# Transposing x as it lands, with the norm applied to the transposed rows, in the first stage of a gMLP, attention and PEER trunk

### What does this kernel compute?

```python
def rmsnorm(x, g):
    y = x * lax.rsqrt(jnp.mean(x * x, axis=-1, keepdims=True) + EPS)
    return y * g

def gmlp_mixer(h, w_in, b_in, ln_g, ln_b, w_s, b_s, w_out, b_out):
    z = jax.nn.gelu(h @ w_in + b_in, approximate=False)     # 1024 -> 6144
    u, v = jnp.split(z, 2, axis=-1)
    v = layernorm(v, ln_g, ln_b)
    ... # mixes v over blocks of 128 positions
    return (u * sv) @ w_out + b_out

x = x + gmlp_mixer(rmsnorm(x, norm_mix_g[0]), ...)
x = x + peer_ffn(rmsnorm(x, norm_ffn_g[0]), ...)   # 8 heads x 16 experts for each token, gathered
x = x + swa_mixer(rmsnorm(x, norm_mix_g[1]), ...)
x = x + peer_ffn(rmsnorm(x, norm_ffn_g[1]), ...)
return rmsnorm(x, norm_out_g)
```

### What does the change do?

The load of the broadcast weights goes; the weights come as columns. TensorE transposes x itself, VectorE multiplies the transposed rows by the weight columns and then by the reciprocal root, which a product with ones has spread over all partitions. The outer block lies as 128 half rows, its sums of squares are joined by two products with ones, and VectorE writes `hT_ext` in eight operations. The outer products begin behind chunk 3 instead of 2. GpSimd's loads wait until 12 chunks are split, and the row sums of the mixing weights move from step 15 to 23.

```diff
-EXT_AFTER = 2
+EXT_AFTER = 3
+
+LOADS_AFTER = 12
...
-        x_ext, h_ext, bias_rows = within(e0, e0 + 12 * KB, ("x_ext", [P, D], F32), ("h_ext", [P, D], F32),
-                                         ("bias_rows", [2 * BIAS_ROWS, HALF], F32))
+        x_ext, h_ext, bias_rows, xT, ext_rstd, ext_ssq = within(
+            e0, e0 + 12 * KB, ("x_ext", [P, HALF], F32), ("h_ext", [P, HALF], F32),
+            ("bias_rows", [2 * BIAS_ROWS, HALF], F32), ("xT", [P, DC, P], F32),
+            ("ext_rstd", [P, EXT], F32), ("ext_ssq", [P, 1], F32))
...
             sp.dma_start(x[:], a["x_win"]).then_inc(x_in[0], DONE)
-            sp.dma_start(gain[:], a["mix0"].partition_broadcast(P)).then_inc(gain0_in, DONE)
             sp.dma_start(ident[:], a["ident"]).then_inc(ident_in, DONE)
+            sp.dma_start(gain_cols[:], a["gain_cols"]).then_inc(gain_cols_in, DONE)
+            sp.dma_start(x_ext[:], a["x_ext"]).then_inc(x_in[1], DONE)
             for n in range(CHUNKS):
-                if n == 1:
-                    sp.dma_start(x_ext[0:EXT, :], a["x_ext"]).then_inc(x_in[1], DONE)
...
             pool.memset(ones[:], 1.0).then_inc(consts_set, 1)
             pool.memset(eps[:], EPS).then_inc(consts_set, 1)
-            for to, name in ((iota, "iota"), (mask, "mask"), (sink, "sink"),
-                             (gain_cols, "gain_cols"), (q_bias, "q_bias")):
+
+            pool.wait_ge(hi_done, LOADS_AFTER)
+            for to, name in ((iota, "iota"), (mask, "mask"), (sink, "sink"), (q_bias, "q_bias")):
                 pool.dma_start(to[:], a[name]).then_inc(const_in, DONE)
             for to, name in ((ws, "ws"), (ws_ext, "ws_ext"), (bs, "bs")):
                 pool.dma_start(to[:], a[name]).then_inc(ws_in, DONE)
             pool.dma_start(ws_rows[:], a["ws_rows"]).then_inc(ws_rows_in, DONE)
-            load_gain("ffn0", 2 * HALVES)
+            pool.dma_start(gain[:], a["ffn0"].partition_broadcast(P)).then_inc(gain_in, DONE)
...
-                act.wait_ge(tr_done, half + 1)
+                act.wait_ge(xT_done, half + 1)
                 blocks = slice(half * HALF_BLOCKS, (half + 1) * HALF_BLOCKS)
-                nc.scalar.activation(hT_hi[:, blocks, :].rearrange("p c t -> p (c t)"), ps[:, half, :],
-                                     ACT.Copy).then_inc(hT_hi_done, 1)
...
+            act.wait_ge(x_in[0], DONE)
+            nc.scalar.activation(h[:, half_cut(0)], x[:, half_cut(0)], ACT.Square,
+                                 accum_out=ssq[:, N_WIN, 0:1]).then_inc(ssq_done, 1)
             norm_root(N_WIN, 1)
+            act.wait_ge(x_in[1], DONE)
+            nc.scalar.activation(h_ext[:], x_ext[:], ACT.Square, accum_out=ext_ssq[:]).then_inc(ext_ssq_done, 1)
             split_hi(0)
-            for half in range(HALVES):
-                evict_hT_hi(half)
+            evict_hT_hi(0)
             split_hi(1)
-            norm_stats(N_EXT)
-            norm_root(N_EXT, 2)
+            act.wait_ge(ext_sum_mm, 1)
+            nc.scalar.activation(ext_rstd[:], ps[:, 7, 0:EXT], ACT.Sqrt, scale=1.0 / D,
+                                 bias=eps[:]).then_inc(std_done, 1)
             nc.scalar.preload_act_table(ACT.Gelu)
-            for n in range(2, AHEAD):
-                split_hi(n)
+            split_hi(2)
+            evict_hT_hi(1)
+            split_hi(3)
             act.wait_ge(bias_rows_in, 2 * DONE)
             nc.scalar.activation(bias_hl[:], bias_rows[0:2 * BIAS_ROWS, :], ACT.Copy).then_inc(bias_hi_done, 1)
             act.wait_ge(token_sum_in, DONE)
             nc.scalar.activation(own_sum_r[:], token_sum[:, 0:OWN], ACT.Copy).then_inc(own_sum_r_done, 1)
-
-            act.wait_ge(tr_done, HALVES + 1)
-            nc.scalar.activation(hT_ext[:].rearrange("p c t -> p (c t)"), ps[:, 2, :], ACT.Copy).then_inc(hT_ext_done, 1)
...
+            def xT_gain(half):
+                dve.wait_ge(tr_done, half + 1)
+                blocks = slice(half * HALF_BLOCKS, (half + 1) * HALF_BLOCKS)
+                seq.add(nc.vector.tensor_tensor(
+                    xT[:, blocks, :], ps[:, half, :].rearrange("p (c t) -> p c t", t=P),
+                    gain_cols[:, 0, blocks].unsqueeze(2).broadcast_to([P, HALF_BLOCKS, P]), ALU.mult))
+
+            def scale_xT(half):
+
+                blocks = slice(half * HALF_BLOCKS, (half + 1) * HALF_BLOCKS)
+                nc.vector.tensor_tensor(
+                    xT[:, blocks, :], xT[:, blocks, :],
+                    ps[:, 3, 0:P].unsqueeze(1).broadcast_to([P, HALF_BLOCKS, P]), ALU.mult).then_inc(xT_done, 1)
             def evict_hT_lo(half):
                 dve.wait_ge(hT_hi_done, half + 1)
                 blocks = slice(half * HALF_BLOCKS, (half + 1) * HALF_BLOCKS)
-                nc.vector.tensor_tensor(hT_lo[:, blocks, :].rearrange("p c t -> p (c t)"), ps[:, half, :],
-                                        hT_hi[:, blocks, :].rearrange("p c t -> p (c t)").bitcast(F32),
+                nc.vector.tensor_tensor(hT_lo[:, blocks, :], xT[:, blocks, :], hT_hi[:, blocks, :].bitcast(F32),
                                         ALU.subtract).then_inc(hT_lo_done, 1)
...
-            norm_rstd(N_WIN, 1)
-            dve.wait_ge(gain0_in, DONE)
-            normalise(N_WIN, rows_in(N_WIN), h_done)
+            dve.wait_ge(x_in[0], DONE)
+            nc.vector.tensor_tensor_reduce(h[:, half_cut(1)], x[:, half_cut(1)], x[:, half_cut(1)], 1.0, 0.0, ALU.mult,
+                                           ALU.add, ssq[:, N_WIN, 1:2]).then_inc(ssq_done, 1)
+            dve.wait_ge(ssq_done, HALVES)
+            nc.vector.tensor_tensor(ssum[:, N_WIN:N_WIN + 1], ssq[:, N_WIN, 0:1], ssq[:, N_WIN, 1:2],
+                                    ALU.add).then_inc(ssum_done, 1)
+            dve.wait_ge(gain_cols_in, DONE)
+            xT_gain(0)
+            norm_rstd(N_WIN, 0)
+            dve.wait_ge(ident_in, DONE)
+            rstd_on_diagonal(N_WIN)
+            dve.wait_ge(ext_ssq_done, 1)
+            nc.vector.tensor_scalar(diag[:, 0, :], ident[:], ext_ssq[:], None, ALU.mult).then_inc(ext_diag_done, 1)
+            xT_gain(1)
+            dve.wait_ge(bcast_mm, 1)
+            seq.wait()
+            scale_xT(0)
             split_lo(0)
-            for half in range(HALVES):
-                evict_hT_lo(half)
+            evict_hT_lo(0)
             split_lo(1)
-            norm_rstd(N_EXT, 2)
-            normalise(N_EXT, rows_in(N_EXT), h_done)
-            for n in range(2, AHEAD):
-                split_lo(n)
+            scale_xT(1)
+            split_lo(2)
+            evict_hT_lo(1)
+            dve.wait_ge(std_done, N_EXT + 1)
+            nc.vector.reciprocal(ext_rstd[:], ext_rstd[:]).then_inc(rstd_done, 1)
+            split_lo(3)
+            dve.wait_ge(rstd_done, N_EXT + 1)
+            for c in range(DC):
+                at_col = c % HALF_BLOCKS * P + c // HALF_BLOCKS * EXT
+                ins = nc.vector.scalar_tensor_tensor(hT_ext[:, c, :], ps[:, 2, at_col:at_col + EXT], gain_cols[:, 0, c:c + 1],
+                                                     ext_rstd[:], ALU.mult, ALU.mult)
+            ins.then_inc(hT_ext_done, 1)
...
-                if i == 15:
+                if i == 23:
...
-            transposes(h, h_done, 0)
-            pe.wait_ge(hT_lo_done, HALVES)
+            pe.wait_ge(x_in[0], DONE)
+            for c in range(DC):
+                half, at_col = c // HALF_BLOCKS, c % HALF_BLOCKS * P
+                mm = nc.tensor.transpose(ps[:, half, at_col:at_col + P], x[:, c * P:(c + 1) * P], ident[:])
+                if at_col == HALF - P:
+                    mm.then_inc(tr_done, 1)
+            pe.wait_ge(x_in[1], DONE)
+            for c in range(HALF_BLOCKS):
+                mm = nc.tensor.transpose(ps[:, 2, c * P:(c + 1) * P], x_ext[:, c * P:(c + 1) * P], ident[:])
+            mm.then_inc(tr_done, 1)
+            pe.wait_ge(consts_set, 2)
+            pe.wait_ge(diag_rstd_done, 1)
+            nc.tensor.matmul(ps[:, 3, 0:P], ones[:].broadcast_to([P, P]), rstd_diag[:], start=True, stop=True,
+                             skip_group_check=True).then_inc(bcast_mm, 1)
+            pe.wait_ge(ext_diag_done, 1)
+            for j in range(2):
+                mm = nc.tensor.matmul(ps[:, 7, 0:EXT], ones[:].broadcast_to([P, P]), diag[:, 0, j * EXT:(j + 1) * EXT],
+                                      start=j == 0, stop=j == 1, skip_group_check=True)
+            mm.then_inc(ext_sum_mm, 1)
             for g in range(V_GROUPS):
                 bank = 4 + 2 * (g % 2)
                 if g >= 2:
@@ -1218,16 +1250,13 @@
                     pe.wait_ge(v_gelu, 2 * (g - 1))
                 for q in range(PER_GROUP):
                     n = AT_V + PER_GROUP * g + q
+                    if n < PER_GROUP and n % 2 == 0:
+                        pe.wait_ge(hT_lo_done, n // 2 + 1)
                     win_products(n, q, bank)
                     if n < EXT_AFTER:
 
                         continue
                     if n == EXT_AFTER:
```

(100 more changed lines are left out.)

### What did one profiled run look like?

One profiled execution on the slowest core, in us unless ns is written; L12 is line 12 of the kernel. 1 busy time (PEld: TensorE's weight loads), 2 busy tenths in 40 slices (PEclk: granted clock), 3 DMA queues, 4 the chain that ended last, 5 costly groups with the idle time before them and its releaser, 6 DMA issues.

```text
span 751.8 us, 6341 instructions; the slowest of 8 cores (745.0 to 751.8 us)
## 1 busy us (share of the span) xinstructions
PE 531.9 (71%) x2104; PEld 259.2 (34%) x2104; DVE 466.7 (62%) x1026; ACT 187.0 (25%) x391; POOL 187.5 (25%) x195
## 2 busy tenths in 40 slices
PE   2999999998599886866666667766666787533333
PEld 1555676776244442422222222222222353100000
DVE  2466588995865856857658567576555421875554
ACT  3454597663121130120200200102000221211001
POOL 2100000003533333333333323333331000634420
PEclk9999999999799999999999999999999996655555
DMA  8999799999999999999999999999999999999995
GB/s 249 265 328 332 262 309 316 316 338 337 336 331 340 340 333 340 341 343 331 341 329 337 347 332 335 337 329 338 340 337 334 328 330 343 280 342 346 341 344 186
DMA packets 44177, 243.67 MB, mean 324 GB/s; under 512 B 5168, under 2 KB 5600, under 8 KB 23664
## 3 DMA queue, kind: packets, MB, share of 16 engines
q0 software_dynamic: 25392, 176.54, 69.9%
q1 hardware_dynamic: 18752, 66.72, 27.2%
HBM read 243.12 MB, written 0.13 MB: 324 GB/s over the span
## 4 chain that ended last, share of the span: by engine, by line
DMA 59%; PE 25%; DVE 8%; issue 4%; ACT 1%; SPq 1%; POOL 0%; DVEq 0%; ACTq 0%
DMA uv<-experts,expert 54%; DMA raw<-stream 6%; PE ps L1190 5%; PE ps L1034 4%; PE ps L1035 3%; PE ps L1036 3%; PE ps L1065 3%; DVE w_lo L676 2%; DVE diag L855 1%; PE ps L1352 1%; DVE uv L838 1%; PE ps L1101 1%; SPq L367 1%; PE ps L1041 1%; PE ps L1196 1%
## 5 line engine op out<-in xcount | busy, mean ns | idle before, releaser
L1190 PE MATMUL ps<-uv,diag 128*128 128x512 f32 x512 | 261.2, 636 | 120.3 <-DVE diag L855 119.9
L838 DVE CUSTOM_DVE_ANT_0 uv<-uv,h_sb 128x1024 f32<-128x1024 f32 x160 | 196.0, 1225 | 149.4 <-DMA uv<-experts,expert 149.0
L405 POOL DMA_INDIRECT uv<-experts,expert x158 | 168.8, 1068 | 366.4 <-PE ps L1190 241.6
L1190 PEld LDWEIGHTS ps<-uv,diag 128*128 128x128 f32 x512 | 90.3, 194 | 275.1 <-DVE diag L855 209.2
L512 ACT ACTIVATE act_v<-dot 128x1 f32<-128x1 f32 x160 | 32.5, 203 | 420.0 <-DVE dot L838 419.6
L676 DVE TENSOR_TENSOR w_lo<-raw,w_hi 128x1024 fp32r<-128x1024 f32 x72 | 85.7, 1220 | 42.9 <-ACT w_hi L454 42.3
L454 ACT ACTIVATE w_hi<-raw 128x1024 fp32r<-128x1024 f32 x72 | 75.6, 1059 | 59.3 <-DMA raw<-stream 22.2
L1196 PE MATMUL ps<-uv,diag 128*32 128x256 f32 x256 | 34.6, 634 | 62.6 <-DVE diag L855 62.6
L855 DVE TENSOR_SCALAR diag<-ident,act_v,gate 128x128 f32<-128x128 f32 x128 | 51.0, 399 | 22.0 <-ACT act_v L512 21.5
L1034 PE MATMUL ps<-w_hi,hT_hi 128*128 128x512 f32 x96 | 41.8, 435 | 5.5 <-DVE hT_lo L703 4.3
L1035 PE MATMUL ps<-w_lo,hT_hi 128*128 128x512 f32 x96 | 38.8, 404 | 0.0
(11 more groups left out here) (216 smaller groups left out, 464.2 us busy)
## 6 DMA issues: line engine op xcount, KB each, us to landing
raw<-stream SPq DMA_DIRECT2D x124, 512.0 KB, 15.1
gb<-ln_gb POOLq DMA_DIRECT2D x8, 384.0 KB, 9.3
uv<-experts,expert POOLq DMA_INDIRECT x158, 23.4
keys<-keys POOLq DMA_DIRECT2D x2, 1024.0 KB, 17.6
ws_rows<-ws_rows POOLq DMA_DIRECT2D x1, 768.0 KB, 17.1
x_sb<-x_win SPq DMA_DIRECT2D x1, 512.0 KB, 4.2
gain<-mix SPq DMA_DIRECT2D x1, 512.0 KB, 6.5
ws<-ws POOLq DMA_DIRECT2D x1, 512.0 KB, 11.8
```

The lines of the kernel that those rows point to most:

```text
L405: pool.indirect_dma_start(uv[:, n % UV, :], None, a[f"experts{layer}"], bass.IndirectOffsetOnAxis(expert[:, s:s + 1], 0)).then_inc(uv_in[n ...
L838: nc.vector.tensor_tensor_reduce(uv[:, r, 0:D], uv[:, r, 0:D], h[:], 1.0, 0.0, ALU.mult, ALU.add, dot[:, s:s + 1]).then_inc(dot_done, 1)
L1190: mm = nc.tensor.matmul(ps[:, ACC + half, :], diag[:, at_diag, :], uv[:, r, D + half * HALF:D + (half + 1) * HALF], start=s == 0, stop=last)
```

### What were the times without the change?

| | before |
| --- | --- |
| median of the runs | 753.31 us (752.46 to 777.71) |
| the profiled execution's own time | 753.63 us |
| its span, slowest core | 751.8 us |
| spans of the 8 cores | 745.0 to 751.8 us |
| PE, DVE, ACT busy | 71%, 62%, 25% |
| DMA | 243.67 MB, mean 324 GB/s |
| load of x, issue to landing | 4.2 us |
| load of the broadcast mixer norm weights | 512 KB, 6.5 us |

### What was expected?

Bounds: a start chain of small steps behind small loads, then full TensorE, with DMA bytes limiting the gathers. Room of 5.2 us plus 1.6 for dropped weights sums to 6.8, 6.3 counted: 747.0 us, 743.5 to 751.0 in 8 of 10 cases.

### Faster or slower?

Faster: a run takes 0.66% less time than it did.

The ratio of the changed kernel to the kernel before is 0.9934, with a 95% interval of 0.9907 to 0.9961. Against 754.55 us, the median of 26 runs of the kernel before, that is 749.6 us: a gain of 5.0 us (2.9 to 7.0). The plain median of the changed kernel's 26 runs, 765.92 us, can't be set beside it: 17 of them, with one or more pairs of cores at a lower granted TensorE clock, took 764 us and more (of the 26 of the kernel before, 5 did), which the ratio leaves out, and whether the change makes them more frequent no run here settles.

The account below looks back on a forecast made before the run.

Parts of the forecast that it names:

- First product near 11.5 us and first bias at 23 to 24: Kernel start to first column group: first product 5 us earlier than 16.51 us, first bias 7 to 8 earlier than 31.43.
- That the identity held the transposes: Kernel start: transposes of h wait until 10.22 us for the identity, queued behind x and the broadcast weights.
- TensorE is full from there, so the shift arrives at the end of the stage: After the first bias: TensorE is busy 27.88 of 28 us, so the bias's gain is gained at the stage's end.
- The shift is worth only what room the transfers have, 5.2 us, plus 1.6 us for the dropped 512 KB: Whole kernel: transfer room 3.8 + 0.5 + 0.8 = 5.2 us, dropped weights 1.6; sum 6.8 us, 6.3 counted.
- Moving the other loads behind chunk 11 removes no byte; their 3.4 MB are paid later.: First stage: deferring these loads saves no bytes; their 3.4 MB are paid later, in the room this stage has.
- The other side: Middle of first stage: deferred loads meet the stream, split weights come late, costing 7 to 10 us beyond the start's saving.

### Why was the prediction right, and where a step of it missed?

The prediction was 747.0 us, 6.3 us less than 753.31, with a range of 743.5 to 751.0. The measured ratio of 0.9934 is a gain of 5.0 us (2.9 to 7.0), 749.6 us where the kernel before takes 754.55.

**The main cause of the gain is that TensorE finishes its first column group 7.2 us earlier, and this for two reasons of about equal size: GpSimd's loads, which nothing needs yet, no longer compete with the first 512 KB chunks, and x is transposed as it lands, without waiting for broadcast weights and normalised rows.** The first bias, the product that closes that group, moved from 31.1 to 23.9 us in the median core, and the same shift, 7.3 us, is found at the first gather, 150 us later. With only the loads reordered (GpSimd's loads deferred, the identity ahead of the broadcast weights, the rows still normalised before the transposes, no byte less) the first bias came at 27.9 us, 3.2 us earlier, and the kernel gained 3.1 us. With the transposed order of work, but the constants and mixing weights asked for from the first microseconds as before and the other loads from about 26 us, the first bias came at 27.6, 3.5 us earlier, and the kernel gained 2.1 us (0.5 to 3.8), or 3.5 us over the cores whose mean granted clock stayed near 0.90. The two nearly add up to the 7.2 us; the identity's earlier load is in both, so the split is not exact.

*First product near 11.5 us and first bias at 23 to 24.* The bias is right, 23.59 us on the slowest core near the usual mean clock of 0.90 and 23.9 in the median core. The first product is a little late, 12.13 us on that core and 12.6 in the median core; from 15.75 in the median core before, that is 3.2 us earlier and not 5. The rest of the shift was gained behind it: gaps of 1.1 and 0.7 us closed ahead of 23.10 and 26.09 us, and the outer block's transposes, 0.7 us, now come ahead of the first product. That the identity held the transposes was read correctly: they waited for it until 10.22 us before and start at 5.34 now.

*TensorE is full from there, so the shift arrives at the end of the stage.* Right, 7.3 us at the first gather.

*The shift is worth only what room the transfers have, 5.2 us, plus 1.6 us for the dropped 512 KB.* The sum, 6.8 us, came out near the measured gain, and the last product did come 6.8 us earlier in the median core near the usual clock. That it is made up of these two terms isn't shown: no run drops the 512 KB alone, and the run with only the loads reordered gained 3.1 us of a 3.2 us shift without a byte less. The room was indeed used up (the DMA share between 80 and 92 us went from 0.68 to 0.94). But room read from busy shares failed as an account of added bytes. Four more loads of 512 KB, 2.1 MB and worth 6.2 us at 337 GB/s, cost the kernel before 8.0 us (6.5 to 9.3), though by the shares it had 5.2 us of room; in its profile one pair of cores was served at 279 and 283 GB/s and was late, in two other executions cores 2 to 7 were. The same loads, asked for from 39 us on instead of from 20, cost the changed kernel 3.7 us (1.5 to 5.9), though its shares show little room, so that the gain over the kernel before with the same loads was 10.2 us. So that the sum came so close may in part be luck.

*"Moving the other loads behind chunk 11 removes no byte; their 3.4 MB are paid later."* This step missed: it counts the deferral as worth nothing by itself. The bytes are the same, but when they are asked for decides whether the chunks arrive. With only the loads reordered the kernel before gained 3.1 us. With the wait for 12 split chunks alone taken out of the changed kernel, the time was that of the kernel before (ratio 1.0002): chunks landed late, on one core TensorE stood idle for 3.09 us up to 31.14 us, and its granted clock was 0.50 for the 6 us that followed. The prediction did count on the stream having the queues nearly to itself, but gave the deferral no price of its own.

*The other side, that the deferred loads meet the stream and VectorE waits for them, 7 to 10 us more than the start saves, about 757 us.* It didn't come about, and its own sum doesn't come out: 7 to 10 us on top of 753.31 are 760 to 763 us. In the changed kernel ScalarE waits for chunks for 0.6 to 3.0 us in all on the six cores near the usual clock, and up to 190 us VectorE has no wait for the mixing weights, their rows or the norm's weights at all.

What stays open is how much of the gain a later TensorE start alone would take back. With TensorE held back by 6 us in the changed kernel the granted clock fell to 0.81 for the whole first mixer, and the time, 772.83 us, shows that fall and not the start. Cores that kept a mean clock near 0.90 kept 1.7 us of the gain, where such cores of the changed kernel, in its profiled execution, gained 6.8 us. That fits the cause named above, but it is a choice among cores, and of another set of runs.

### What carries over to other kernels?

At the start of a kernel, ask of each load which instruction needs it first, and issue it no earlier than the loads that are needed before it: with the same 3.4 MB asked for from 1 us on instead of from 34 us on, the changed kernel had no gain left. When a setup chain is shortened, its gain carries on as far as the engines behind it are full, so check one late milestone (here the first gather) and not only the total. Where transfers fill the rest of the kernel, don't count on room read from one core's busy shares: here they showed 5.2 us of it, and 2.1 MB more cost 8.0 us.

### What did the runs show of the hardware that was not expected?

**A third clock.** The trace of the kernel whose first product was held back shows a granted clock of 0.81, between the 1.2 and 2.4 GHz levels, on all eight cores from 40 to 190 us, while TensorE was busy nearly without a gap (138.8 of the last 140 us); cores 4 and 5 of the changed kernel's profiled execution show 0.81 to 0.82 from 30 to 190 us. It stretched the stage between first and last bias from 97.7 to 112.4 us, and it was gone when the gathers, with their gaps, had begun. The Trainium skill ("TensorE: Matmul & The Clock Gate", under "Seeing it yourself") tells of a peak-current limiter that takes the whole die to 13/16 of the clock once three of its cores run dense products. By that rule, the trace agrees in the level (13/16 is 0.81). It differs in the reach: in the changed kernel's profile cores 4 and 5 had a mean clock of 0.868 and 0.865, while 6 and 7 of the same die had 0.902 and 0.900. The measurement decides here.

**A gap costs twice.** In the changed kernel without the wait ahead of GpSimd's loads, core 2's TensorE was idle for 3.09 us up to 31.14 us and then had a granted clock of 0.50 until 37.3 us, so the late chunks cost more than their own wait. On cores 0 and 6 of that execution, which waited 0.8 and 1.3 us for splits, the clock stayed at 1.00. On core 2 products started 0.43 us apart in that stretch. They do so at the first start as well, where the profile shows 1.00: from 12.13 to 16.6 us in the changed kernel (core 1) and from 16.51 to 21.4 us before (core 6), with 0.23 us behind that. So the row of the granted clock doesn't show every slow stretch.

**Pairs of cores.** In the profile of the kernel before with 2.1 MB more, cores 2 and 3 moved 279 and 283 GB/s between 24 and 60 us, where the other six moved 312 to 342, and only these two were late. In two other executions cores 2 to 7 were late, so this pair is not always the slow one. The Trainium skill ("HBM Reference", "Specifications (TRN2)") says that the two cores of a pair share one domain's bandwidth. That the two slow cores are neighbours agrees with it; why this pair got less than the others, no run here shows.
